# A decoder step on one Trainium2 core: the last residual addition moved from VectorE into TensorE's transposes

**Profiler page.** The page is one execution under the profiler, slowest core; times in us unless marked ns, Lnnn a source line. Parts: engine busy times, 40 slices in busy tenths (PEclk is TensorE's granted clock), DMA queues, the critical chain, the costliest instruction groups (busy, mean ns, idle before and its releaser), DMA issues.

```text
span 1384.9 us, 34427 instructions
## 1 busy us (share of the span) xinstructions
PE 1328.7 (96%) x13990; PEld 1269.7 (92%) x13990; DVE 798.4 (58%) x1166; ACT 585.8 (42%) x965; POOL 81.7 (6%) x153
## 2 busy tenths in 40 slices
PE   5899999999989999999999999999998998999997
PEld 4899999999976899999989999998997787999997
DVE  2554553578885655554465555446779557555544
ACT  2532333443565543333463333345336555333442
POOL 4000000110040000000000000002003100000000
PEclk9999999999999999999999999999999999999999
DMA  9978779789989895668875567987997993655552
GB/s 327 274 230 259 217 243 319 218 254 331 295 279 339 268 287 154 177 175 272 256 237 160 156 176 217 302 244 230 314 320 227 322 315 93 173 161 161 144 162 85
DMA packets 423815, 324.49 MB, mean 234 GB/s; under 512 B 15559, under 2 KB 351719, under 8 KB 423696
## 3 DMA queue, kind: packets, MB, share of 16 engines
q1 hardware_dynamic: 421124, 317.03, 75.4%
q0 software_dynamic: 2272, 5.61, 1.2%
q10 hardware_dynamic: 300, 0.13, 0.0%
HBM read 317.93 MB, written 4.78 MB: 233 GB/s over the span
## 4 chain that ended last, share of the span: by engine, by line
PE 88%; DVE 3%; DMA 2%; ACT 2%; SPq 2%; issue 1%; DVEq 1%; POOL 1%; ACTq 0%
PE PS L604 24%; PE PS L606 23%; PE PS L605 23%; PE PS L632 4%; PE PS L666 2%; PE PS L910 2%; PE PS L667 2%; PE PS L668 2%; PE PS L956 1%; DMA direct<-in_cache_sb_v 1%; SPq L486 1%; DMA raw<-in_ffn_w_in 1%; DMA xtok<-in_x_sample 1%; PE PS L676 1%; ACT xsq L1391 1%
## 5 line engine op out<-in xcount | busy, mean ns | idle before, releaser
L1703 DVE TENSOR_TENSOR w_lo<-raw,w_hi 128x1024 fp32r<-128x1024 f32 (+1 forms) x368 | 392.7, 1106 | 445.8 <-ACT w_hi L1316 445.4
L1316 ACT ACTIVATE w_hi<-raw 128x1024 fp32r<-128x1024 f32 (+1 forms) x368 | 337.9, 960 | 657.0 <-PE PS L606 580.1
L604 PE MATMUL PS<-a_hi,w_hi 128*128 128x288 f32 x1760 | 524.1, 298 | 1.2 <-issue 1.2
L605 PE MATMUL PS<-a_lo,w_hi 128*128 128x288 f32 x1760 | 519.2, 295 | 0.0
L606 PE MATMUL PS<-a_hi,w_lo 128*128 128x288 f32 x1760 | 517.6, 294 | 0.0
L604 PEld LDWEIGHTS PS<-a_hi,w_hi 128*128 128x128 f32 x1760 | 329.8, 187 | 3.7 <-issue 3.3
L605 PEld LDWEIGHTS PS<-a_lo,w_hi 128*128 128x128 f32 x1760 | 330.3, 188 | 1.5 <-issue 1.3
L606 PEld LDWEIGHTS PS<-a_hi,w_lo 128*128 128x128 f32 x1760 | 331.4, 188 | 0.0
L605 PE MATMUL PS<-h_lo,w_hi 128*128 128x288 f32 x704 | 208.4, 296 | 0.0
L604 PE MATMUL PS<-h_hi,w_hi 128*128 128x288 f32 x704 | 208.1, 296 | 0.0
L606 PE MATMUL PS<-h_hi,w_lo 128*128 128x288 f32 x704 | 208.0, 296 | 0.0
(11 more groups left out here) (325 smaller groups left out, 1171.1 us busy)
## 6 DMA issues: line engine op xcount, KB each, us to landing
raw<-in_ffn_w_in SPq DMA_DIRECT2D x176, 512.0 KB, 5.0
direct<-in_cond_w SPq DMA_DIRECT2D x240, 256.0 KB, 5.0
direct<-in_cache_sb_k SPq DMA_DIRECT2D x128, 256.0 KB, 4.3
direct<-in_cache_sb_v SPq DMA_DIRECT2D x128, 256.0 KB, 4.5
raw<-in_ffn_w_out SPq DMA_DIRECT2D x64, 384.0 KB, 3.8
raw<-in_mix_w_in SPq DMA_DIRECT2D x48, 512.0 KB, 7.0
raw<-in_ffn_w_out SPq DMA_DIRECT2D x64, 320.0 KB, 4.6
side<-in_cond_w SPq DMA_DIRECT2D x48, 256.0 KB, 5.1
```

The source lines that it names most:

```text
L604: pe.matmul(out, whi, hi, start=begins and i == 0, stop=False)
L605: pe.matmul(out, whi, lo, start=False, stop=False)
L1316: act.activation(w_hi[:, s, at_:at_ + n], raw[:, s, at_:at_ + n], ACT.Copy)\
L1703: tt(w_lo[:, s, at_:at_ + n], raw[:, s, at_:at_ + n], w_hi[:, s, at_:at_ + n], ALU.subtract).then_inc(lo_done.sem, 1)
```

**Starting point.**

- time, median of 3 runs: 1383.35 us (1381.6 to 1384.65)
- span of the profiled execution: 1384.9 us
- PE busy: 1328.7 us, 96% of the span
- PE weight loads busy: 1269.7 us, 92%
- VectorE busy: 798.4 us, 58%
- ScalarE busy: 585.8 us, 42%
- GpSimd busy: 81.7 us, 6%

**Computes.**

```python
def rmsnorm(x, w):
    xf = x.astype(jnp.float32)
    y = xf * lax.rsqrt(jnp.mean(xf * xf, axis=-1, keepdims=True) + EPS)
    return (y * w.astype(jnp.float32)).astype(x.dtype)

def decoder_layer(x, c, ...):
    m = (jax.nn.silu(c) @ cond_w + cond_b).reshape(c.shape[0], N_COND, 1, D_MODEL)
    def post(i, h, y, rw):
        return h + rw * m[:, 3 * i + 2] * rmsnorm(y, norm_post[i])
    ...
    x = post(2, x, swiglu(pre(2, x), ffn_w_in[1], ffn_w_out[1]), MACARON_W)
    return x, ...
```

**Patch.** The transposes at the end become two sets that meet in the same places of PSUM. The first 24 turn the eight blocks of X as it stands ahead of the last addition, and open the accumulation in six banks; they stand directly behind the column sums and wait for no semaphore. The second 24 turn Y, pair by pair as VectorE has multiplied it by `rstd`, and add it in PSUM. VectorE multiplies the four pairs one after the other, with no drain and no addition between them. The banks are assigned anew (`TOKEN_BANKS`), and the copies read them there.

```diff
@@ -403,6 +403,7 @@
         y_out = signal("y_out")
         
         ROWS = 7
+        TOKEN_BANKS = ((2, 3), (6, 7), (4, 0))
 
         block = ctx.enter_context(nc.Block())
 
@@ -1287,12 +1288,20 @@
                 if l + 1 < L:
                     layer_seam(l)
 
+            def by_token(src, k, begins, ends):
+
+                for i in range(3):
+                    sl, n = token_tile(i)
+                    last = pe.matmul(PS[0:n, TOKEN_BANKS[i][k // 4], (k % 4) * P:(k % 4) * P + P], src[:, k, sl],
+                                     ident[:, :], is_transpose=True, start=begins and k % 4 == 0, stop=ends and k % 4 == 3)
+                return last
+
+            for k in range(KB):
+                by_token(X, k, True, False)
             for k in range(KB):
                 if k % 2 == 0:
-                    pe.wait_ge(x_upd.sem, x_upd.at(L - 1, 4 + k // 2 + 1))
-                for i in range(3):
-                    sl, n = token_tile(i)
-                    last = pe.transpose(PS[0:n, 2 * i + k // 4, (k % 4) * P:(k % 4) * P + P], X[:, k, sl], ident[:, :])
+                    pe.wait_ge(rooted_pair.sem, rooted_pair.at(L - 1, 4 + k // 2 + 1))
+                last = by_token(Y, k, False, True)
                 if k % 4 == 3:
                     last.then_inc(out_t.sem, 1)
 
@@ -1686,7 +1695,7 @@
                 act.wait_ge(out_t.sem, h + 1)
                 for i in (0, 2):
                     n = P if i < PT_ else NS
-                    act.activation(xtok[0:n, i, h * D // 2:(h + 1) * D // 2], PS[0:n, 2 * i + h, :], ACT.Copy)\
+                    act.activation(xtok[0:n, i, h * D // 2:(h + 1) * D // 2], PS[0:n, TOKEN_BANKS[i][h], :], ACT.Copy)\
                         .then_inc(out_copied.sem, 1)
 
 
@@ -1795,9 +1804,7 @@
 
                 if after is None:
                     for j in range(KP):
-                        rooted(j)
-                        dve.drain()
-                        added(j)
+                        rooted(j).then_inc(rooted_pair.sem, 1)
                     return
                 for j in range(2):
                     rooted(j).then_inc(rooted_pair.sem, 1)
@@ -2237,7 +2244,7 @@
 
             for h in range(2):
                 dve.wait_ge(out_t.sem, h + 1)
-                cp(xtok[:, 1, h * D // 2:(h + 1) * D // 2], PS[:, 2 + h, :]).then_inc(out_got.sem, 1)
+                cp(xtok[:, 1, h * D // 2:(h + 1) * D // 2], PS[:, TOKEN_BANKS[1][h], :]).then_inc(out_got.sem, 1)
```

**Effect.** The kernel needs nearly the same time, 0.36% less.

The changed kernel takes 1380.58 us (median of 6 runs, 1377.07 to 1383.74) against 1384.96 us (1381.6 to 1386.69), a ratio of 0.9964 with a 95% interval of 0.9949 to 0.998. By that interval it is faster by 0.2 to 0.5%. The profiled execution has a span of 1378.3 us, 6.6 us less than the one of before.

What follows compares the result with a forecast made beforehand. The prediction took the serial end, paced by VectorE's scaling and adding, as the bound. Both engines' sides would end at 1377.5 us against 1380.59 us, 3.1 us earlier, giving 1380.3 us, 8 times in 10 between 1378.8 and 1382.0 us.

Steps and rivals of the forecast that it cites:

- What bounds the end: After the last column sums: VectorE's alternation of scaling and adding sets the pace, two instructions of 0.76 us per pair, four pairs.
- The turns of x start at the end of the column sums, where TensorE used to wait: TensorE at the end: 24 added transposes of x can start at 1372.48 us and end near 1374.84 us.
- The clock: TensorE's clock in the final turns: 0.50 in the middle of the old turns, expected to stay full with the gap filled.
- the other way it named: Clock falls nevertheless: 48 turns at 0.177 us end near 1381.4 us, 0.8 us later than now; kernel about 1384.2 us.
- The size of a turn: TensorE's final transposes: 0.098 us each at full clock, six in 0.59 us of weight loads, last result 0.29 us later.
- VectorE and TensorE end together: Last turns: TensorE's last result at 1377.5 us; VectorE's scalings by 1376.59 us plus 0.88 us of turns, 1377.5 us as well.
- The stores: Behind the last turns: copies and stores stay, the first half's expected out of the way before the second half's begin.

**Why the prediction was right, and which terms were off.**

The main cause first: at the end TensorE used to idle while the reciprocal root was made, and then followed VectorE, which scaled and added x pair by pair. The change fills that idle time with the turns of x and takes the additions out of the chain. From the end of the column sums to the end of the last turn it took 8.11 us before and takes 5.24 us after (5.25 us when the change was measured again), and 2.7 us of that reach the end of the span, 0.2% of 1385 us. The time went from 1384.96 to 1380.58 us in six runs each (ratio 0.9964, 0.9949 to 0.998), and the ratio of the second measurement was 0.9976 (0.9956 to 0.9995). The forecast was 1380.3 us within 1378.8 to 1382.0.

That 1380.58 us lies so near to 1380.3 us is in part luck. The forecast took 3.1 us off 1383.35 us, the median of three runs. The end gave 2.7 us, and the median of six runs before is 1384.96 us; these two make 1382.3 us, just outside the range. The other 1.7 us is put down to scatter ahead of the end, and the twelve runs of the second measurement had a median of 1382.87 us. What the experiments bear out is the mechanism and its size at the end.

- **What bounds the end.** The prediction said that VectorE's alternation of scaling and adding sets the pace, two instructions of 0.76 us for each pair. Right: with the idle time filled by 24 turns of data that nobody reads, and the additions left, the stretch was 8.12 us, unchanged, and its last wait was for the last addition.
- **The turns of x start at the end of the column sums, where TensorE used to wait.** Right, and this is the step that carries the gain. With the additions removed but the turns of x held until the scaled y was there, TensorE waited 1.9 us and the stretch was 7.36 us: 0.75 us of the gain was left, and 2.1 us was gone.
- **The clock.** The prediction expected TensorE's clock to stay at full with the idle time filled, and the other way it named was 48 turns at half clock. The granted clock was 1.00 through all 48. Its sum put no gain down to the clock alone; that holds, as a full clock with the old additions gave nothing. The Trainium skill, in "TensorE: Matmul & The Clock Gate", Part 4: PE-mode transpose, states that the full clock does not engage for transposes; the traces, of fp32 turns, differ from that. In the kernel before the clock rose from 0.50 to 1.00 near 1379.65 us, when TensorE had run nothing but transposes since 1376.70 us.
- **The size of a turn.** Here a term was off. The prediction priced a turn at 0.098 us, from six weight loads in 0.59 us, the loads alone. In a long row 24 turns of x start over 2.62 us (1368.41 to 1371.03 us), 0.109 us each, which is 0.5 us more for 48. About half of it came back: the first turn starts 0.17 us ahead of the end of the column sums (1368.41 against 1368.58 us), and the last result came 0.17 us behind the last turn's place in the row (1373.82 against 1373.65 us) where 0.29 us was allowed. So the 48 turns ended 5.24 us behind the column sums and not 5.0 us.
- **VectorE and TensorE end together.** Also off; the prediction gave both sides the same end. VectorE finished its four scalings 1.4 us ahead of the last turn (1372.42 against 1373.82 us); the six turns that follow its last scaling take 0.87 us, so its side would have ended half a microsecond earlier. TensorE ran the 48 turns without a pause and was alone in setting the end.
- **The stores.** The prediction had the first half's stores out of the way before the second half's begin. They just were not: the queue was busy with them until 1374.50 us, and the second half's first tile was ready at 1374.45 us. Its first store was issued 0.09 us behind that, where it was 0.02 us before, and took 0.43 us to issue instead of 0.35 us. The three stores of that half are issued 0.72, 1.20 and 1.71 us behind the last turn, against 0.64, 1.03 and 1.54 us before. That 0.17 us is the difference between 2.87 us at the last turn and 2.7 us at the end. With the turn's size it makes 2.7 us of the forecast 3.1.
- **The rest of the measured difference.** The profiles of the kernel before and of the change differ by 6.6 us, and 3.9 us of that lie ahead of the edited end. They belong to single executions. The kernel with only the idle time filled had 3.8 us of it, with the old end, and the change measured again had only 0.7 us. Most of it arises in one stage of the second mixer, from ScalarE's first copy of the keys to its second copies of the sample heads, which took 59.35 us in the profile of before, with the granted clock down to 0.66 over five microseconds in places, and 55.58, 55.67 and 55.68 us in the three executions whose clock was full there: of the change, with only the idle time filled, and with the turns of x held until the scaled y was there. Whole runs show the same link, though not everywhere: in the six runs of the change 1377.07 and 1378.88 us came at a mean clock of 0.991 and 0.993, 1382.85 and 1383.74 us at 0.986, but the twelve runs with only the idle time filled have 1384.89 us at 0.992 and 1383.08 us at 0.984. That the lower clock makes the stage longer is what the traces suggest; no run changes the clock alone. That the medians lie 4.4 us apart and not 2.7 is put down to this scatter. 2.7 us is a ratio of 0.998, at the edge of the first interval and inside the second. The medians resolve no more: with only the idle time filled, and the old end, the median was 1384.11 us where the kernel before, measured beside it, had 1386.03 us. No run here removes the scatter, so a small effect ahead of the end is not excluded.

Why one opening for each bank serves four blocks of x and four of y: the Trainium skill, in "PSUM — Partial Sum Buffer", The four PSUM rules, says that a matmul without the opening flag adds where TensorE has written since the last opening, and overwrites elsewhere. No run here takes that rule apart; what the trace shows is that adding costs nothing, as the 24 turns of x, which write first, and the 24 of y, which add, both span 2.78 us.

**What to carry to other kernels.**

Where an elementwise addition stands between a scale that comes late and a transpose on TensorE, turn the operand that is ready while the scale is made, and let the second transpose add in PSUM; price both sides, since the added transposes can become the new pace. Ask of each half of such a change whether it gains alone: here filling the idle time alone gave nothing and the additions removed, drains included, gave 0.75 of 2.87 us alone. When a change of 0.2% shows a larger difference, compare the two traces up to the first edited instruction before giving the change credit for all of it.

**What the hardware showed that was not expected.**

- The end's half clock was harmless: with the clock at 1.00 instead of 0.50 the old end took the same 8.1 us.
- TensorE idled 1.9 us after the column sums with the turns of x held until the scaled y was there, and the granted clock stayed at 1.00 over all the turns that followed; in the kernel before, the clock held 1.00 through an idle time of 2.7 us and a burst of six turns, and was down at 0.50 at 1376.3 us, 0.2 us into the next idle time.
- The drains between scaling and adding cost little. The two instructions of a pair took 1.50 us from one scaling to the next, and four scalings without drains started every 0.67 us, so two would take 1.33 us (an estimate: an addition is taken to cost what a scaling does).
- Short drops of the granted clock in the second mixer come and go between executions of the same program: of two of the change, one had none in the stage from the copy of the keys to the copies of the sample heads and one had stretches at 0.67 and 0.74, and the stage took 55.58 and 57.68 us. In the kernel before it took 59.35 us, 3.8 us more than at full clock and more than the whole change is worth.
